# Inverting the chunk matrices of a delta rule in diagonal blocks of 32 instead of 64

## The edit

`T`, `TT`, `X` and the masked M are held as 12 blocks of 32 columns on four groups of 32 partitions for levels 0 to 4, as no entry outside the diagonal blocks of 32 is filled before the sixth level. Each such product is 48 matmuls of 32x32 by 32 on four array positions (rows and columns 32g to 32g+31), into one bank instead of two. The masks, copies and sums of these levels work on 384 columns instead of 768. The diagonal blocks of 32 of M are computed once more, by 48 matmuls of 64x32 by 32 (`mc`), ahead of `mb`, and copied out by VectorE. The sixth level multiplies only the one quarter that is not zero, 24 matmuls of 32x32 by 32 for each of its two products; ScalarE spreads TT to blocks of 64 with a scale of 1 or 0 for each partition, and VectorE copies the quarter in. The table of constants changes accordingly (not shown).

```diff
 LEVELS = [1, 2, 4, 8, 16, 32]
+QB = 32
+INNER = len(LEVELS) - 1
...
-        return [(f"x{n}{b}", "a") for b in range(2)]
+        return [(f"x{n}", "a")]
     if kind == "t":
-        last = n == len(LEVELS) - 1
-        return ([] if last else [(f"t{n}{b}", "v") for b in range(2)]) + [(f"tt{n}{b}", "v") for b in range(2)]
+        return [(f"t{n}", "v")] * (n < INNER) + [(f"tt{n}", "v")]
...
+        blocks_of = "p (m s) -> p m s"
+        twos = [big[:, i].rearrange("p i t -> p (i t)").rearrange("p (w m s) -> p w m s", w=2, s=QB) for i in (0, 5)]
+        Tb, TTb, off_of = twos[0][:, 0], twos[0][:, 1], [twos[1][:, 0], twos[1][:, 1]]
+        Xb = big[:, 4].rearrange("p i t -> p (i t)")[:, 0:12 * QB].rearrange(blocks_of, s=QB)
+        Mb = mo1b[:].rearrange("p b t i s -> p (b t i s)")[:, 0:12 * QB].rearrange(blocks_of, s=QB)
...
+                b = [fill(l, f"mc{hb}") for hb in range(2)]
+                for t in range(TB):
+                    for i in range(3):
+                        for c2 in range(2):
+                            for h in range(2):
+                                for hb in range(2):
+                                    at, s0, o0 = (3 * t + i) * QB, t * P + c2 * CH + h * QB, 64 * c2 + QB * h
+                                    last = mm(b[hb][o0:o0 + QB, at:at + QB], big[64 * hb:64 * hb + 64, 4, i, s0:s0 + QB],
+                                              big[64 * hb:64 * hb + 64, 0, i, s0:s0 + QB], start=True, stop=True)
+                                    if (t, i, c2, h) == (TB - 1, 2, 1, 1):
+                                        done(f"mc{hb}", last)
                 chunk_products("mb", 4)
...
+                def inner(name, lhs, rhs):
+
+                    b = fill(l, name)
+                    for m in range(12):
+                        for g in range(4):
+                            q = slice(QB * g, QB * (g + 1))
+                            last = mm(b[q, m * QB:(m + 1) * QB], lhs(q, m), rhs(q, m), start=True, stop=True)
+                    done(name, last)
...
+                def outer(name, lhs, rhs, lower):
+
+                    b = fill(l, name)
+                    for m in range(12):
+                        for c2 in range(2):
+                            q, o0 = 64 * c2 + QB * lower, 64 * c2 + QB * (1 - lower)
+                            last = mm(b[o0:o0 + QB, m * QB:(m + 1) * QB], lhs(slice(q, q + QB), m), rhs(slice(q, q + QB), m),
+                                      start=True, stop=True)
+                    done(name, last)
...
                     elif kind == "x":
-                        pe.wait_ge(s_mask, l * len(LEVELS) + n + 1)
+                        if n < INNER:
+                            pe.wait_ge(s_mask, l * INNER + n + 1)
                         if n:
-                            emptied(l, f"tt{n - 1}1") if n > 1 else pe.wait_ge(s_mm, l * 2 + 2)
-                        for b2 in range(2):
-                            off = (mo0, mo1)[n % 2]
-                            diag(f"x{n}{b2}", lambda q, t, i: off[q, b2, t, i, :],
-                                 (lambda q, t, i: con(C_ID64, CH)[q, :]) if n == 0 else (lambda q, t, i: Tm[q, b2, t, i, :]), b2)
+                            emptied(l, f"tt{n - 1}") if n > 1 else pe.wait_ge(s_mm, l * 2 + 2)
+                        if n == INNER:
+                            M3 = Mst.rearrange("p b t i s -> p (b t i) s")
+                            outer(f"x{n}", lambda q, m: M3[q, m, QB:CH], lambda q, m: Tb[q, m, :], 0)
+                        else:
+                            off = off_of[n % 2]
+                            inner(f"x{n}", lambda q, m: off[q, m, :],
+                                  (lambda q, m: con(C_IDB, QB)[q, :]) if n == 0 else (lambda q, m: Tb[q, m, :]))
                     elif kind == "t":
-                        emptied(l, f"x{n}1")
-                        if n < len(LEVELS) - 1:
-                            for b2 in range(2):
-                                diag(f"t{n}{b2}", lambda q, t, i: TTm[q, b2, t, i, :], lambda q, t, i: Xm[q, b2, t, i, :], b2)
-                        for b2 in range(2):
-                            diag(f"tt{n}{b2}", lambda q, t, i: Xm[q, b2, t, i, :], lambda q, t, i: TTm[q, b2, t, i, :], b2)
+                        emptied(l, f"x{n}")
+                        if n < INNER:
+                            inner(f"t{n}", lambda q, m: TTb[q, m, :], lambda q, m: Xb[q, m, :])
+                            inner(f"tt{n}", lambda q, m: Xb[q, m, :], lambda q, m: TTb[q, m, :])
+                        else:
+                            outer(f"tt{n}", lambda q, m: Xb[q, m, :], lambda q, m: TTb[q, m, :], 1)
...
                         emptied(l, "w11")
-                        emptied(l, f"tt{len(LEVELS) - 1}1")
+                        emptied(l, f"tt{INNER}")
+                        pe.wait_ge(s_wide, 2 * (l + 1))
...
                     elif kind == "x":
-                        for b2 in range(2):
-                            free(A(Xm[:, b2], six_of(take(f"x{n}{b2}")), ACT.Copy))
+                        b = take(f"x{n}")[:, 0:12 * QB].rearrange(blocks_of, s=QB)
+                        if n < INNER:
+                            free(A(Xb, b, ACT.Copy))
+                        else:
+                            A(Xb[QB:2 * QB], b[QB:2 * QB], ACT.Copy)
+                            free(A(Xb[3 * QB:4 * QB], b[3 * QB:4 * QB], ACT.Copy))
+                            drained(act, l, f"tt{n - 1}")
+                            for h in range(2):
+                                ins = A(TTm.rearrange("p b t i s -> p (b t i) s")[:, :, QB * h:QB * (h + 1)], TTb, ACT.Identity,
+                                        scale=con(C_HALF + h, 1))
+                                ins.then_inc(s_wide, 1)
...
-                drained(pool, l, "mb11")
+                drained(pool, l, "mc1")
                 filled(pool, l, "bo1")
-                for n in range(len(LEVELS)):
+                for n in range(INNER):
                     if n >= 2:
-                        filled(pool, l, f"x{n - 2}1")
+                        filled(pool, l, f"x{n - 2}")
                     if n == 2:
                         pool.wait_ge(s_mm, l * 2 + 2)
-                    off = (mo0, mo1)[n % 2].rearrange("p b t i s -> p (b t i) s")
-                    g.tensor_tensor(off, Mst.rearrange("p b t i s -> p (b t i) s"), bc(con(C_LEVEL + n * CH, CH), 1, 12),
-                                    ALU.mult).then_inc(s_mask, 1)
+                    g.tensor_tensor(off_of[n % 2], Mb, bc(con(C_LEVEL + n * QB, QB), 1, 12), ALU.mult).then_inc(s_mask, 1)
...
+                for hb in range(2):
+                    free(v.tensor_copy(Mb[:, 6 * hb:6 * hb + 6], take(f"mc{hb}")[:, 0:6 * QB].rearrange(blocks_of, s=QB)))
                 masked_products("mb", Mst, Arb)
...
                     elif kind == "x" and n == 0:
-                        drained(dve, l, "x01")
-                        dve.wait_ge(s_mask, l * len(LEVELS) + 1)
-                        i64 = bc(con(C_ID64, CH), 1, 12)
-                        tt(twelve(Tm), twelve(Xm), i64, ALU.add).then_inc(s_mm, 1)
-                        tt(twelve(TTm), twelve(mo0), i64, ALU.add).then_inc(s_mm, 1)
+                        drained(dve, l, "x0")
+                        dve.wait_ge(s_mask, l * INNER + 1)
+                        one = bc(con(C_IDB, QB), 1, 12)
+                        tt(Tb, Xb, one, ALU.add).then_inc(s_mm, 1)
+                        tt(TTb, off_of[0], one, ALU.add).then_inc(s_mm, 1)
                     elif kind == "t":
-                        for w, M_ in (("t", Tm), ("tt", TTm)):
-                            if w == "t" and n == len(LEVELS) - 1:
-                                continue
-                            for b2 in range(2):
-                                b = take(f"{w}{n}{b2}")
-                                o = M_[:, b2].rearrange("p t i s -> p (t i s)")
-                                free(tt(o, b[:, 0:RW], o, ALU.add))
+                        if n < INNER:
+                            for w, M_ in (("t", Tb), ("tt", TTb)):
+                                free(tt(M_, take(f"{w}{n}")[:, 0:12 * QB].rearrange(blocks_of, s=QB), M_, ALU.add))
+                        else:
+                            b = take(f"tt{n}")[:, 0:12 * QB].rearrange(blocks_of, s=QB)
+                            dve.wait_ge(s_wide, 2 * (l + 1))
+                            for c2 in range(2):
+                                ins = v.tensor_copy(twelve(TTm)[64 * c2:64 * c2 + QB, :, QB:CH], b[64 * c2:64 * c2 + QB])
+                            free(ins)
```

More of the change, by code:

```diff
@@ L58 @@
 C_IDENT, C_CAUSAL, C_BLK, C_ONES = 0, 128, 384, 512
-C_STRICT, C_INCL, C_LEVEL, C_ID64 = 640, 704, 768, 1152
-C_RESET, C_CBIAS, C_C01, C_LT, C_GT, C_INV, C_FOLD, C_END = 1216, 1472, 1502, 1532, 1548, 1564, 1596, 1612
+C_STRICT, C_INCL, C_LEVEL, C_IDB = 640, 704, 768, 928
```

(12 more changed lines are left out.)

## The program it belongs to

```python
def _rwkv7_step(state, inp):
    r_t, w_t, k_t, v_t, kk_t, a_t = inp
    sa = jnp.einsum('bhvk,bhk->bhv', state, -kk_t)
    state = (state * w_t[:, :, None, :] + sa[..., None] * (kk_t * a_t)[:, :, None, :]
             + v_t[..., None] * k_t[:, :, None, :])
    return state, jnp.einsum('bhvk,bhk->bhv', state, r_t)
...
    _, ys = lax.scan(_rwkv7_step, jnp.zeros((B, H, N, N), jnp.float32), xs)
```

## The kernel as it stood

| | before |
|---|---|
| time of the profiled execution | 984.18 us |
| span in the profile | 982.4 us |
| mean granted TensorE clock | 0.914 of full speed |
| TensorE busy | 827.8 us, 84% |
| VectorE busy | 692.7 us, 71% |
| ScalarE busy | 383.5 us, 39% |
| GpSimd busy | 51.1 us, 5% |
| line 893 in the trace | 1632 TensorE records in two stretches, 201.5 to about 247 us and 671.6 to about 718 us |

### One profiled run, no edit

One profiled execution on the slowest core, in us unless ns is written; L12 is line 12 of the kernel. 1 busy time (PEld: TensorE's weight loads), 2 busy tenths in 40 slices (PEclk: granted clock), 3 DMA queues, 4 the chain that ended last, 5 costly groups with the idle time before them and its releaser, 6 DMA issues.

```text
span 982.4 us, 15523 instructions
## 1 busy us (share of the span) xinstructions
PE 827.8 (84%) x5799; PEld 627.1 (64%) x5799; DVE 692.7 (71%) x1310; ACT 383.5 (39%) x668; POOL 51.1 (5%) x66
## 2 busy tenths in 40 slices
PE   0498996789898789999959899757997868999994
PEld 0486644478853567777748665436985347877773
DVE  6757767766445789999745756776654678999983
ACT  2000104234333476787520000233432247777751
POOL 0000111120000000000000001203000000000000
PEclk9999998799879599999979999958987959999997
DMA  8998894410023359999695699400000215999961
GB/s 318 380 322 322 280 342 171 131 43 3 2 87 131 127 187 362 355 355 361 204 315 198 237 320 308 143 1 2 4 1 2 95 77 175 362 362 350 363 213 43
DMA packets 134104, 197.74 MB, mean 201 GB/s; under 512 B 14224, under 2 KB 85634, under 8 KB 134018
## 3 DMA queue, kind: packets, MB, share of 16 engines
q1 hardware_dynamic: 132866, 195.50, 57.7%
q10 hardware_dynamic: 1152, 1.05, 0.5%
HBM read 194.44 MB, written 1.05 MB: 199 GB/s over the span
## 4 chain that ended last, share of the span: by engine, by line
PE 22%; issue 20%; DVE 7%; DMA 2%; ACT 0%; POOL 0%; DVEq 0%; POOLq 0%; SPq 0%; ACTq 0%
PE bank L741 4%; PE bank L758 3%; PE bank L1039 3%; PE bank L893 3%; PE bank L675 1%; DVE modulation_acc L1590 1%; DMA weight_ring<-in_w_in_dram 1%; PE bank L1089 1%; PE bank L1090 1%; PE bank L1091 1%; PE bank L903 1%; PE bank L1200 1%; PE bank L825 1%; DMA modulation_ring<-in_w_mod_dram 1%; DVE rwkv_T L1756 1%
## 5 line engine op out<-in xcount | busy, mean ns | idle before, releaser
L1978 DVE TENSOR_TENSOR gate_up_low<-weight_ring,gate_up_high 128x1024 fp32r<-128x1024 f32 x128 | 150.2, 1217 | 11.3 <-ACT gate_up_high L1374 11.3
L1374 ACT ACTIVATE gate_up_high<-weight_ring 128x1024 fp32r<-128x1024 f32 x128 | 131.0, 1056 | 53.1 <-DMA weight_ring<-in_moe_w_up_dram 39.8
L1089 PE MATMUL bank<-gate_up_high,slot_T_high 128*128 128x512 f32 x256 | 103.8, 405 | 2.3 <-DVE gate_up_low L1978 1.3
L1090 PE MATMUL bank<-gate_up_low,slot_T_high 128*128 128x512 f32 x256 | 101.0, 395 | 0.0
L1091 PE MATMUL bank<-gate_up_high,slot_T_low 128*128 128x512 f32 x256 | 100.9, 394 | 0.0
L758 PE MATMUL bank<-weight_ring,activations_T 128*128 128x384 f32 (+2 forms) x256 | 96.0, 532 | 1.1 <-DMA weight_ring<-in_w_in_dram 1.1
L741 PE MATMUL bank<-activations_T,weight_ring 128*128 128x256 f32 x416 | 94.0, 386 | 2.5 <-DVE activations_T L1669 2.5
L1590 DVE SCALAR_TENSOR_TENSOR modulation_acc<-modulation_ring,silu_c,modulation_acc 128x512 f32<-128x512 f32 x119 | 90.2, 758 | 6.5 <-DMA modulation_ring<-in_w_mod_dram 2.3
L741 PEld LDWEIGHTS bank<-activations_T,weight_ring 128*128 128x128 f32 x416 | 80.1, 194 | 15.8 <-issue 5.0
L758 PEld LDWEIGHTS bank<-weight_ring,activations_T 128*128 128x128 f32 x256 | 49.8, 197 | 43.5 <-issue 20.4
L1978 DVE TENSOR_TENSOR down_low<-weight_ring,down_high 128x1024 fp32r<-128x1024 f32 x64 | 75.6, 1222 | 0.3 <-DVEq L471 0.3
(11 more groups left out here) (316 smaller groups left out, 1339.0 us busy)
## 6 DMA issues: line engine op xcount, KB each, us to landing
modulation_ring<-in_w_mod_dram SPq DMA_DIRECT2D x44, 1024.0 KB, 6.5
weight_ring<-in_moe_w_gate_dram SPq DMA_DIRECT2D x64, 512.0 KB, 4.7
weight_ring<-in_moe_w_up_dram SPq DMA_DIRECT2D x64, 512.0 KB, 5.9
weight_ring<-in_moe_w_down_dram SPq DMA_DIRECT2D x32, 1024.0 KB, 6.2
weight_ring<-in_w_in_dram SPq DMA_DIRECT2D x10, 2048.0 KB, 10.4
weight_ring<-in_w_out_dram SPq DMA_DIRECT2D x4, 2048.0 KB, 13.2
weight_ring<-in_w_mod_dram SPq DMA_DIRECT2D x4, 1024.0 KB, 11.8
weight_ring<-in_w_in_dram SPq DMA_DIRECT2D x2, 1608.0 KB, 9.3
```

Of the source, the lines that this page charges most:

```text
L1089: mm(out_, a_hi, b_hi, start=start, stop=False)
L1090: mm(out_, a_hi, b_lo, start=False, stop=False)
L1374: A(parts(gu_hi[j], 4 * c)[part], parts(ring[:, j], 4 * c)[part], ACT.Copy).then_inc(s_guhi[c], 1)
L1978: tt(lo, w, hi.bitcast(F32), ALU.subtract).then_inc(lo_sem, 1)
```

## Timing with the edit

The kernel now needs 1.2% more time.

After the change the kernel takes 998.6 us (median of 4 runs, 989.31 to 1001.26) against 984.78 (4 runs, 983.53 to 985.86): a ratio of 1.0123, interval 1.0079 to 1.0166. It is 13.8 us slower, outside the predicted range of 968 to 987 us. The profiled execution took 1001.26 us, with a span of 999.5 and a mean granted clock of 0.895. Its four runs scatter over 12 us, the four of before over 2.3, but 13 and 7 more runs of the kernel before, taken beside the experiments, scatter over 10 and 12 us too.

The account below looks back on a forecast made before the run. TensorE was to set the pace from the third level on. Per layer, savings of 0.9, 0.7, 1.4 and 0.2 us less about 1.3 for `mc` net 1.9, 3.8 in both: 980.5 us, range 968 to 987.

Parts of the forecast that it names:

- The price of one product: Inversion levels: a product of 96 records of 32 columns on four positions takes 1.25 us, where it took 1.4.
- levels 2 to 4: three products, 0.15 us each, saving: Middle levels of the inversion, paced by TensorE: three products, each 0.15 us shorter, save 1.4 us together per layer.
- the pace of a short burst: Four 64-column records on four positions in 0.05 to 0.07 us, 13 to 17 ns each, used to price the new product.
- The other side: Slow tail: TensorE can't sustain small records, 29 ns each; product 2.8 us, about 1014 us; slower by over 0.2% had 0.22.
- The terms of the first levels: Start of the inversion: level 0 saves 0.9 us and level 1 saves 0.7 in each layer.
- the two sums with I: Level 0 of the inversion: the two additions of I halve, from 0.95 us to 0.5 each.
- level 0: First level of the inversion: saves 0.9 us per layer through the two halved additions of I.
- Level 1: Second level of the inversion, where TensorE waits for VectorE: saves 0.7 us per layer.
- the additional product of M's diagonal blocks costs its length: Ahead of the inversion: the 96 records of `mc`, about 1.3 us, push back `mb` and lie on the path in full.
- the net of that stretch would be a loss: Ahead of the inversion: `mc` costs about 1.3 us per layer, with no saving counted there against it.
- the later stages pass on what this one loses: Stages behind the inversion depend on it, so its net change, forecast as 3.8 us saved in both layers, arrives at the end.

## Review

### Why the prediction was wrong

The prediction: four positions make a product of 48 small matmuls take 1.25 us instead of 1.4, VectorE's halved sums give back a little in the first levels, the extra product of M's diagonal blocks costs its 1.3 us; together 1.9 us less in each of the two layers, 980.5 us. The kernel took 998.6 us instead of 984.8.

**The main cause: TensorE runs out of instructions.** In the trace they come to it in packets of 256, and at the fastest four packets in a row came 3.25 to 3.8 us apart, 3.6 on average. A float32 matmul is two records, each a weight load and a matmul, so a packet lasts 128 records. One of the middle levels of the doubling had 170 records, 340 instructions, in 7.64 us; it now has 314 records, some 630 instructions, which is 2.5 packets or 9 us. The three such levels of each layer last 8.5 to 11.3 us. All eight long pauses that are not waits for another engine, in the first layer's inversion, fall on the same place when TensorE's instructions are counted in groups of 256, and so do the seven of the second layer. With one matmul of 64 columns for two blocks, so the same columns on the same positions by half the instructions, the stretch from the first product of the inversion to the first step of the recurrence took 40.3 us instead of 58.7 (before the change 48.3), and the kernel 964.8 us (the odd blocks' products were not the right ones in it). With the instructions as they are and the columns doubled it took 57.9 us, and the kernel 998.8: no more than with 32 columns. So the number of instructions sets the time here, neither the columns nor the 32x32 positions nor the single bank.

**Then the clock.** The pauses in which TensorE waited for nothing that the profile shows are 9.7 us in the first layer, against 1.6 before. The same steps at half the clock (scores 1.5 to 1.65 us instead of 0.93, transposes 1.54 instead of 0.88, products of 64x64 2.49 instead of 1.61) add another 8 us, summed over the rows that are longer than at full clock. These 8 us and the additional 8 us of pauses, less some 6 us for faster products and shorter sums, make the 10.4 us; the 6 are what is left over, not measured by themselves. From 200 to 250 us the clock was at the full 2.4 GHz before; after the change it stood at half (1.2 GHz) from 209.4 to 216.2, 229.9 to 233.3 and 240.1 to 250.4 us. Ahead of these TensorE had paused for 2.3 us (until 209.0), for 0.7 and 2.0 us (until 228.0), and for 1.1 and 0.6 us (until 239.9). Before the change no fall followed TensorE's waits of 1.6 and 0.9 us at the start of the inversion. With half the instructions it was full again from 210 to 250 us, also when half the columns were left out. But it stood at half for over 25 us in the kernel before with its 64x64 matmuls cut into two of 32 columns, without a pause in its products, so such pauses are not the only way to lose it. What brings it down is open, and so is the exact split of the loss. The scatter between runs, 12 us here and 10 to 12 in longer series of the kernel before, was not explained either.

**Point by point.** The price of one product was wrong, on the safe side: 0.82 us instead of 1.25, as records of 32 columns on four positions start every 8.5 ns. The step that failed came after it: "levels 2 to 4: three products, 0.15 us each, saving". It took the pace of a short burst (16 records, 13 to 17 ns each) for a pace that a level can hold, and had no term for the supply of instructions; these levels became 0.9 to 3.6 us longer instead of 0.45 shorter. The other side was named, with 29 ns for each record and 1014 us, and the packets indeed bring one record in about 28; but it was taken for a limit of the record, with 0.22 for any slower kernel, where the instruction packets in the trace could have been counted beforehand: eight in 50 us before the change. The terms of the first levels held or were too small: the two sums with I took 0.56 us each instead of 0.95, and level 0 took 3.4 and 2.7 us instead of 4.1, the first of these with a pause of 1.1 in it. Level 1, where 0.7 less was forecast, took 1.6 us more in the first layer and 0.8 in the second, for its pauses.

That the additional product of M's diagonal blocks costs its length held, and was short of what it costs alone: added to the kernel before and not used, it is 1.2 us long and made the stretch ahead of the inversion 2.5 and 1.8 us longer, and the kernel 5.5 us slower; what goes beyond its length are rows that ran at half clock. That the net of that stretch would be a loss did not hold: it became 2.8 and 0.6 us shorter. GpSimd starts its masks earlier and masks half as much, and two VectorE instructions on 12 elements a partition, which had taken 1.28 and 1.46 us beside GpSimd, take 0.17 and 0.18: 2.4 us less, against 1.2 for the additional product, and TensorE gets what it waits for 1.2 us earlier in both layers. With GpSimd held back as before, the two took 0.47 and 0.66. The prediction overlooked this gain. The rest, 1.6 us more won in the first layer and 0.6 lost in the second, is the clock under the products that follow. That the later stages pass on what this one loses held: 17.3 us later at the first step of the recurrence in the second layer, 17.1 us in the span.

### What to carry to other kernels

Before cutting matmuls into smaller ones, count instructions, not only columns: divide the weight loads, matmuls and waits of a stretch by 256 and compare with the time that the same number of instruction packets needs in the trace, 3.3 to 4 us each here. Small matmuls on several positions pay where the stretch has instructions to spare, or where one matmul can serve several blocks. A pause marked "issue", for which the profile shows no other engine, in the midst of a loop without waits is the sign; look whether it returns at a fixed count of instructions. And where a tiny VectorE instruction takes over 1 us beside a GpSimd one, look whether it ends with it: here it was waiting for it.

### What the runs showed of the hardware

- TensorE got 256 instructions in 3.25 to 3.8 us, 3.6 on average over four packets, 28 ns for each pair of a weight load and a matmul; a packet was 0.9 to 1.4 us on its way, and the pause ended 1.2 to 1.5 us after it had landed.
- A record of a 32x32 matmul on four positions took 8.5 ns with 32 columns and 14 ns with 64; on two 64x64 positions 29 ns with either.
- The granted clock was 0.50 over 25 us in which TensorE was busy without a break, in the kernel before with its 64x64 matmuls cut into two of 32 columns (1066 us).
- A VectorE instruction on 12 elements a partition took 0.17 us alone, 0.47 beside a GpSimd mask of 384 columns and 1.28 beside one of 768.
